# Mixer A's relative bias added by VectorE in float32 instead of by a TensorE product, and the first sequence's final norm in pieces

## The edit

In mixer A the two identity products of a unit with bias are left out, and one DVE addition puts the float32 table on the scores of both heads in PSUM, ahead of the exponential. The table keeps its float32 buffer: the constant is subtracted in place, and the next pair's table is loaded when a pair begins, where before each pair's load was issued with its own use. The final norm of the first sequence becomes a queue of 54 small items (loads, squares of a quarter, the sum with its root, scale and store of a quarter), and after each up product of the last FFN's second half, from step 6 on, one item is taken from it.

```diff
@@ -543,6 +543,12 @@
                     items.append(None)
             return [parts[0][0], parts[1][0]], items
 
+        def run(queue):
+            if queue:
+                f_ = queue.pop(0)
+                if f_:
+                    f_()
+
         def ffn_chain(specs, ready=False, after=None, extra=None):
             st = {}
             blocks = [(spec, b) for spec in specs for b in range(2)]
@@ -587,6 +593,8 @@
                 def fn(w):
                     for s in range(4):
                         up(w[0], j, s)
+                        if after is None:
+                            run(pend)
                 return fn
 
             def head_fn(w):
@@ -648,31 +656,55 @@
                         assert not pend
                 return fn
 
-            def final_fn(n):
-                def fn(_w):
-                    (f, src, srcR, dst, dstR, gcol, final), b = blocks[n]
-                    hold = {}
-
-                    sqb = reg('a', SQ0, 4096)
-                    sqb = (sqb[0].rearrange('p (c t) -> p c t', c=8), sqb[1])
-
-                    def ld(s):
-                        x3, xR = x_load(dst, dstR, b * 4 + s)
-                        hold[s] = ((cnt['xn'] - 1) % 2, x3, xR)
-
-                    def fin(s):
-                        sb = b * 4 + s
-                        k, x3, xR = hold[s]
-                        norm_core(x3, xR, 8, G_FINAL, x3, xR, float(D), sqb)
-                        dma(outT.rearrange('(c p) t -> p c t', p=128)[:, :, sb * 512:(sb + 1) * 512], x3,
-                            [xR], list(outR[sb]), 'fo%d' % k)
-                    ld(0)
-                    ld(1)
-                    for s in range(4):
-                        fin(s)
-                        if s + 2 < 4:
-                            ld(s + 2)
-                return fn
+            def final_items(n):
+                (f, src, srcR, dst, dstR, gcol, final), b = blocks[n]
+                out3 = outT.rearrange('(c p) t -> p c t', p=128)
+                hold = {}
+
+                def load(s):
+                    x3, xR = x_load(dst, dstR, b * 4 + s)
+                    k = (cnt['xn'] - 1) % 2
+                    qR = [AT('x', k * 4096 + q * 1024, 1024) for q in range(4)]
+                    for r in qR:
+                        r.lw = xR.lw
+                        r.rd = []
+                    hold[s] = (k, x3, qR)
+
+                def square(s, q):
+                    k, x3, qR = hold[s]
+                    if q == 0:
+                        hold['sq'] = [reg('a', SQ0 + i * 1024, 1024) for i in range(4)]
+                    sq, sqR = hold['sq'][q]
+                    sq3 = sq.rearrange('p (c t) -> p c t', c=2)
+                    sch.add('act', lambda e: e.activation(sq3, x3[:, 2 * q:2 * q + 2, :], AF.Square), [qR[q]], [sqR])
+
+                def total(s):
+                    ps, psR = P[7]
+                    for c in range(8):
+                        sq, sqR = hold['sq'][c // 2]
+                        MM(ps[:], ones[:], sq[:, c % 2 * 512:(c % 2 + 1) * 512], c == 0, c == 7, [sqR, onesR], [psR])
+                    rs, rsR = hold['rs'] = rstd[nxt('rstd', 2)]
+                    sch.add('act', lambda e: e.activation(rs[:], ps[:], AF.Ln, bias=epsc[:, 0:1], scale=1.0 / D),
+                            [psR, epsR], [rsR])
+                    sch.add('act', lambda e: e.activation(rs[:], rs[:], AF.Exp, scale=-0.5), [rsR], [rsR])
+
+                def scale(s, q):
+                    k, x3, qR = hold[s]
+                    sb = b * 4 + s
+                    rs, rsR = hold['rs']
+                    for c in (2 * q, 2 * q + 1):
+                        sch.add('dve', lambda e, c=c: e.scalar_tensor_tensor(
+                            x3[:, c, :], x3[:, c, :], gains[:, G_FINAL + c:G_FINAL + c + 1], rs[:],
+                            ALU.mult, ALU.mult), [qR[q], rsR, gR], [qR[q]])
+                    dma(out3[:, 2 * q:2 * q + 2, sb * 512:(sb + 1) * 512], x3[:, 2 * q:2 * q + 2, :],
+                        [qR[q]], [outR[sb][2 * q], outR[sb][2 * q + 1]], 'fo%d' % (k * 4 + q))
+
+                items = [partial(load, 0), partial(load, 1)] + [None] * 4
+                for s in range(4):
+                    items += [partial(square, s, q) for q in range(4)] + [None, None, partial(total, s)]
+                    items += [partial(scale, s, q) for q in range(4)]
+                    items.append(partial(load, s + 2) if s + 2 < 4 else None)
+                return items
 
             def tail_load(n, s):
                 (f, src, srcR, dst, dstR, gcol, final), b = blocks[n]
@@ -687,6 +719,7 @@
 
             def tail_fn(n):
                 def fn(w):
+                    assert not pend
                     (f, src, srcR, dst, dstR, gcol, final), b = blocks[n]
                     wt = list(w)
                     for i in range(4, 8):
@@ -754,7 +787,7 @@
                 for j in range(skip, NJ):
                     step([('f', f, 'in', j)], up_fn(j))
                     if spec[6] and b > 0 and j == 5:
-                        step([], final_fn(n - 1))
+                        step([], lambda _w, n=n: pend.extend(final_items(n - 1)))
                 if n == last:
                     step([('f', f, 'out', i) for i in range(4)], tail_fn(n))
                     break
@@ -770,12 +803,6 @@
                 step([], ahead)
                 for i in range(8):
                     step([('f', f, 'out', i)], down_fn(n, i))
-
-        def run(queue):
-            if queue:
-                f_ = queue.pop(0)
-                if f_:
-                    f_()
 
         def wo_tail(wt, slots, near, aos, src, srcR, dst, dstR, t0, bank, key):
             order = [(s_, i) for s_ in range(4) for i in range(8)]
@@ -846,7 +873,6 @@
                     p_, pR_ = reg('a', PT0 + k * 1024, 1024)
                     st['pT'].append((p_.rearrange('p (h t) -> p h t', h=2), pR_))
                 st['bias'] = [reg('s', k * 512, 512) for k in range(2)]
-                st['btb'] = [reg('a', BT0 + k * 512, 512) for k in range(2)]
             step([], setup)
 
             def proj_groups(a, w):
@@ -906,15 +932,20 @@
             def rng(r):
                 return (0, (r + 1) * 128) if r <= 3 else ((r - 4) * 128, 512)
 
+            def bias_load(a):
+                if a < 8:
+                    bt, btR = st['bias'][a % 2]
+                    dma(bt, bias_d[a], [], [btR], 'bias%d' % (a % 2))
+
             def bias_fn(a):
-                bk = a % 2
-                bt, btR = st['bias'][bk]
-                dma(bt, bias_d[a], [], [btR], 'bias%d' % bk)
-                btb, btbR = st['btb'][bk]
+                if a == 0:
+                    bias_load(0)
+                bias_load(a + 1)
+                bt, btR = st['bias'][a % 2]
                 for hh in range(2):
                     sch.add('dve', lambda e, hh=hh: e.tensor_scalar(
-                        btb[:, hh * 256:(hh + 1) * 256], bt[:, hh * 256:(hh + 1) * 256],
-                        cvec[:, 2 * a + hh:2 * a + hh + 1], None, ALU.subtract), [btR, cvR], [btbR])
+                        bt[:, hh * 256:(hh + 1) * 256], bt[:, hh * 256:(hh + 1) * 256],
+                        cvec[:, 2 * a + hh:2 * a + hh + 1], None, ALU.subtract), [btR, cvR], [btR])
 
             def scores(u):
                 if u >= len(units):
@@ -923,19 +954,19 @@
                 if u % NU == 0:
                     bias_fn(a)
                 (qT, qR), (kT, kR), _ = st['qkv'][a % 2]
-                btb, btbR = st['btb'][a % 2]
+                bt, btR = st['bias'][a % 2]
+                bt3 = bt.rearrange('p (h t) -> p h t', h=2)
                 kt = 4 * QB - 4 + r
                 c0, c1 = rng(r)
                 sp2, spRs = bank_pair(2 * (u % 2))
                 pT, pTR = st['pT'][u % 3]
                 for hh in range(2):
                     MM(sp2[:, hh, c0:c1], kT[:, kt * 128:(kt + 1) * 128],
-                       qT[:, hh, QB * 512 + c0:QB * 512 + c1], True, r < 3, [kR, qR], [spRs[hh]])
+                       qT[:, hh, QB * 512 + c0:QB * 512 + c1], True, True, [kR, qR], [spRs[hh]])
                 if r >= 3:
                     g0, g1, b0 = (c0, min(c0 + 256, 512), 0) if r >= 4 else (0, 128, 128)
-                    for hh in range(2):
-                        MM(sp2[:, hh, g0:g1], ident[:], btb[:, hh * 256 + b0:hh * 256 + b0 + (g1 - g0)], False, True,
-                           [identR, btbR], [spRs[hh]])
+                    sch.add('dve', lambda e: e.tensor_tensor(
+                        sp2[:, :, g0:g1], sp2[:, :, g0:g1], bt3[:, :, b0:b0 + g1 - g0], ALU.add), spRs + [btR], spRs)
                 sch.add('act', lambda e: e.activation(pT[:, :, c0:c1], sp2[:, :, c0:c1], AF.Exp), spRs, [pTR])
                 if r <= 3:
                     fill(pT[0:64, :, c1 - 64:c1], 0.0, [], [pTR])
```

## The computation

```python
def rms_norm(x, g):
    y = x * lax.rsqrt(jnp.mean(x * x, axis=-1, keepdims=True) + EPS)
    return y * g

# layer 0, mixer A: 16 heads of 64, chunks of 64 frames, a band of 576 keys
bias = rel_table[:, rel_idx].astype(jnp.float32)        # (H, CHUNK, BAND), distance clipped to +-128
s = jnp.einsum('bqhd,bkhd->bhqk', qc, kb).astype(jnp.float32) * scale + bias
p = jax.nn.softmax(s, axis=-1)
o = jnp.einsum('bhqk,bkhd->bqhd', p, vb)
...
# end of layer 1
h = h + 0.5 * swiglu(rms_norm(h, ffn2_norm[1]), ffn2_w_in[1], ffn2_w_out[1])
return rms_norm(h, final_norm)
```

## Where the time went without the edit

| | before |
|---|---|
| median of 2 runs | 5803.65 us (5800.52 to 5806.77) |
| profiled execution | 5784.88 us, span 5783.3 us |
| PE busy | 5482.0 us (95%) |
| DVE busy | 1734.9 us (30%) |
| ACT busy | 1620.6 us (28%) |
| chain that ended last | PE 85%, DVE 5%, DMA 4%, ACT 3%, issue 3% |

### Profiler output for the unedited kernel

How to read it: one execution, slowest core, us unless ns; L and a number is a source line. 1 busy time by engine, 2 the same in 40 slices (tenths; PEclk the granted TensorE clock), 3 DMA queues, 4 the chain that set the end, 5 groups by cost and what they waited for, 6 DMA issues and landing times.

```text
span 5783.3 us, 80638 instructions; the slowest of 8 cores (5773.2 to 5783.3 us)
## 1 busy us (share of the span) xinstructions
PE 5482.0 (95%) x29472; PEld 2622.1 (45%) x29472; DVE 1734.9 (30%) x2616; ACT 1620.6 (28%) x2253; POOL 253.7 (4%) x658
## 2 busy tenths in 40 slices
PE   7999999998998999999999999889888989998898
PEld 3444444664664444444444444334444444443343
DVE  2122123444444113112112112343343432132212
ACT  3111110563664111111111112244553441111211
POOL 0000001001000000000000000000000000000000
PEclk9999999999999999999999999999999999999999
DMA  5245235125127226326325424612451253264432
GB/s 128 38 111 140 37 78 139 26 59 168 23 59 200 38 54 169 66 45 159 85 42 143 104 40 116 170 40 70 121 150 44 63 155 82 40 156 111 117 55 88
DMA packets 236351, 539.04 MB, mean 93 GB/s; under 512 B 19648, under 2 KB 19648, under 8 KB 235968
## 3 DMA queue, kind: packets, MB, share of 16 engines
q1 hardware_dynamic: 190608, 360.82, 19.9%
q0 software_dynamic: 45360, 173.07, 17.8%
HBM read 597.80 MB, written 109.05 MB: 122 GB/s over the span
## 4 chain that ended last, share of the span: by engine, by line
PE 85%; DVE 5%; DMA 4%; ACT 3%; issue 3%; DVEq 0%; POOL 0%; SPq 0%; ACTq 0%; POOLq 0%
PE ps L394 85%; DVE arena L524 2%; ACT arena L939 1%; DVE arena L1336 1%; DMA xn<-xs 1%; DMA rr<-xs 1%; DVE arena L465 1%; DMA arena<-cosT 0%; DMA wbf<-wblob 0%; DVE arena L1189 0%; DMA xn<-xT 0%; DMA arena<-sinT 0%; ACT arena L504 0%; DMA rr<-xT 0%; DVE arena L798 0%
## 5 line engine op out<-in xcount | busy, mean ns | idle before, releaser
L394 PE MATMUL ps<-arena,wbf 128*128 128x512 bf16 x19616 | 4314.3, 380 | 73.3 <-DVE arena L798 17.4
L394 PEld LDWEIGHTS ps<-arena,wbf 128*128 128x128 bf16 x19616 | 1906.3, 98 | 2383.4 <-issue 148.7
L584 DVE TENSOR_TENSOR arena<-sg,ps 128x512 bf16<-128x512 f32 x704 | 484.0, 688 | 1939.7 <-PE ps L394 1875.9
L582 ACT ACTIVATE sg<-ps 128x512 f32<-128x512 f32 x704 | 420.2, 597 | 1962.4 <-PE ps L394 1957.7
L394 PE MATMUL ps<-arena 128*128 128x512 bf16 (+6 forms) x3936 | 788.9, 336 | 77.9 <-DVE arena L1058 26.5
L394 PEld LDWEIGHTS ps<-arena 128*128 128x128 bf16 (+1 forms) x3936 | 320.0, 97 | 417.0 <-issue 247.2
L939 ACT ACTIVATE arena<-ps 128x1024 bf16<-128x1024 f32 (+1 forms) x448 | 304.7, 701 | 393.4 <-PE ps L394 387.8
L1308 ACT ACTIVATE rr<-ps 128x1024 bf16<-128x1024 f32 (+1 forms) x320 | 285.4, 896 | 342.1 <-PE ps L394 340.3
L639 DVE SCALAR_TENSOR_TENSOR rr<-ps,rr 128x512 f32<-128x512 f32 x224 | 154.8, 691 | 753.0 <-PE ps L394 468.4
L524 DVE SCALAR_TENSOR_TENSOR arena<-xn,gains_sb,rstd 128x512 bf16<-128x512 f32 x448 | 335.7, 749 | 147.9 <-ACT rstd L515 113.3
L424 POOL DMA_DIRECT2D wbf<-wblob x302 | 160.2, 531 | 3972.4 <-PE ps L394 3904.5
(11 more groups left out here) (52 smaller groups left out, 1268.1 us busy)
## 6 DMA issues: line engine op xcount, KB each, us to landing
xn<-xs SPq DMA_DIRECT2D x56, 2048.0 KB, 14.6
wbf<-wblob POOLq DMA_DIRECT2D x210, 512.0 KB, 5.3
xs<-rr SPq DMA_DIRECT2D x236, 256.0 KB, 2.8
rr<-xs SPq DMA_DIRECT2D x172, 256.0 KB, 4.6
wbf<-wblob POOLq DMA_DIRECT2D x60, 704.0 KB, 7.4
arena<-xs SPq DMA_DIRECT2D x104, 256.0 KB, 5.4
xs<-arena SPq DMA_DIRECT2D x104, 256.0 KB, 4.3
rr<-xT SPq DMA_DIRECT2D x64, 256.0 KB, 4.1
```

The costliest lines, as they stand in the source:

```text
L394: sch.add('pe', lambda e: e.matmul(out, lhsT, rhs, start=start, stop=stop, skip_group_check=skip), rd, wr)
L582: sch.add('act', lambda e: e.activation(sgt[:], pg[:], AF.Silu), [pgR], [sgR])
L584: sch.add('dve', lambda e: e.tensor_tensor(av, sgt[:], pu[:], ALU.mult), [sgR, puR], [st['act'][s][1]])
```

## Forecast, written ahead of the run

PE was taken to bind mixer A, busy 38.8 of 40 us. 5804 us plus 64 for mixer A (waits for additions less removed products) minus 47 for the final norm gave about 5820 us, within 5768 to 5866.

## On the chip

The edit cost 0.68% of the run time.

The kernel became slower by a little: the ratio to the kernel before is 1.0068, with a 95% interval of 1.0043 to 1.0093, which is 39 us (25 to 54 us) of 5804. In some executions one die or both run at a lower granted clock and take some per cent longer; the ratios and execution times here leave those out. The profiled execution took 5844.52 us, with a span of 5843.0 us on the slowest core. In it two cores, 6 and 7, ran their first FFN, which the change doesn't touch, at a granted clock of 0.81 and then 0.89 of full speed; in those 200 us core 6 did 125 products fewer than core 5, at 0.216 us each an estimated loss of 27 us.

A forecast was written before the change was run, and what follows sets the result against it.

The forecast's parts named there:

- No change by the bound: Whole kernel: about 5820 us against 5804, within 5768 to 5866; chance of same 0.91, slower 0.06, faster 0.03.
- +64 - 47 = +17 us: Whole kernel: mixer A loses net 4 us a pair, 64 us in all, and the final norm gives back 47 us.
- The final norm gives 47 us: End of last FFN: of 54 us excess between two weight issues, 32 sums of squares (about 7 us) stay, the rest is hidden.
- The additions cost PE about 7 us a pair in waits: Mixer A: 304 DVE additions between scores and exponential make PE wait about 7 us more in each head pair.
- a narrow addition: Mixer A: a DVE addition narrower than 512 elements, put at 0.38 us.
- the handover to ACT: Mixer A: about 0.2 us for the handover, counted in the 0.6 to 0.9 us by which each addition lengthens the chain.
- the longer chain: Mixer A: each addition lengthens scores, addition, exponential by 0.6 to 0.9 us, only partly covered by PE's products.
- the queue behind the copies: Mixer A: part of PE's 7 us a pair, as an addition also queues behind the projections' copies on DVE.
- The products removed give 53 us of PE, 3.3 us a pair: Mixer A: bias products left out, 384 of 256 columns at 0.108 us and 224 of 128 at 0.054, over 16 pairs.
- rounding to 4 us a pair: Mixer A: net of about 7 us waits and about 3.3 us removed products, taken as +4 us a pair.
- the additions queue so badly: Mixer A: each of 19 units a pair costs another 0.4 us of PE, 120 us, giving 5940 us; slower had chance 0.06.
- the waits stay covered: Mixer A: if PE's waits stay covered, the time falls towards 5720 us; faster had chance 0.03.

## Review

### Why the prediction was right, and which of its terms was not

The main cause of the measured outcome, 39 us slower at a ratio of 1.0068 (1.0043 to 1.0093), is that mixer A's bias addition stands in series between the scores on PE and the exponential on ACT. Mixer A went from 830.6 to 915.2 us, and this outweighs the 47.3 us that the final norm gave. With the same additions made beside that chain (DVE as busy, 556 us; the exponential not waiting for them) mixer A took 831.7 us: 83.5 us of its 84.6 us growth go with the place of the addition. That the two nearly agree is in part chance: leaving the products out gave 36.0 us, and the additions beside the chain took 37.2 us of that back.

- *"No change by the bound", 5820 us, 5768 to 5866.* The time is 5804 times 1.0068, 5843 us: no change by 2%, within the range, on the slower side as the sum of +64 - 47 = +17 us said. On core 0 the sum was +84.6 - 47.3 = +37.3 us, over twice the net change forecast: the range was wide enough for a term that was off by 17 us.
- *The final norm gives 47 us, because ACT and DVE are nearly idle among the up products and only 32 sums of squares stay.* Right in mechanism and size: 275.2 us became 227.9 us, and with the norm in pieces alone the same stretch was again 227.92 us. Of its 16 steps, four are 1.7 us longer than 13.8, which are the sums.
- *The additions cost PE about 7 us a pair in waits.* Right in size: without any bias a pair takes 40.8 us, with the additions 48.0, a difference of 7.2 us, or 121 us in mixer A where the prediction had 112. Its parts were near: a narrow addition took 0.43 us for 0.38, the handover to ACT 0.15 for 0.2. The prediction named the longer chain first and the queue behind the copies second. The runs bear out that order, though they don't part the two cleanly: the additions beside the chain bring a pair to 42.7 us (1.9 us, for a fuller queue and for scores that still wait for an addition's end), and in the chain to 48.0 (5.3 us more). With the additions in the chain, shortening the copies on DVE by 75 us in mixer A took 1.9 us off a pair.
- *The products removed give 53 us of PE, 3.3 us a pair.* This term was too large. Without products and without additions mixer A is 36.0 us shorter than before, and a pair 2.0 us. The price of the products in the stream was right, but the prediction took all of it as gained. The products had stood between a unit's scores and the next products, while PE would have waited for an exponential anyway: its waits for exponentials were 22.0 us with the products and 38.0 us without. The difference, 16 us of 53, comes back as waiting. With 36 for 53 and 121 for 112 the sum is -36 + 121 - 47 = +38 us, beside the +37.3 measured. The prediction's own terms, -53 + 112 - 47, give +12; rounding to 4 us a pair made them +17.
- *The ways out: over 2% slower if the additions queue so badly that they cost another 120 us, near 5720 us if the waits stay covered.* Neither came: PE's waits grew, and the kernel stayed within 2%. The first is near at hand, though: the same work with the projection groups at other units took 992.7 us in mixer A, a ratio of 1.0218 (1.0193 to 1.0244). The cost hangs on which waits the other work happens to cover.

The clock isn't the cause for the pairs. Of the 83.5 us, PE's idle time makes 56.6; the other 26.9 are PE busy for longer with the same 5258 products, at a mean granted clock of 0.96 where it was 0.98 with the additions beside the chain. But this doesn't set the pace: of ten pairs of the changed kernel, four at a granted clock of 1.00 take 47.6 to 48.2 us and six at 0.96 take 47.8 to 48.4. The two stretches with a sequence's last pair and its output projections grew by 7.6 and 6.5 us, where a pair grew by 5.1; what the clock took of that wasn't separated.

### What to carry to other kernels

Price an instruction that moves to a less busy engine by the chain that it enters and the buffers that let the next unit start. A DVE addition of 0.43 to 0.70 us between a matmul and its exponential, made 19 times in a pair of 28 units, cost 5.3 us a pair more than the same addition beside that chain, although DVE was busy for only 30 of 48 us. And work taken off a busy engine is worth less than its busy time when it filled gaps (here 36 us for 53): leave it out altogether in one run, and the difference is what can be won. A serial piece like the norm, whose engines idle elsewhere, can give back nearly its whole wait when it is cut up and put among other work: here 47 of 54 us, all but its own products.

### What the runs showed of the hardware

PE's clock fell behind two short waits. In the changed kernel PE waited 1.55 and 1.52 us between 1578.9 and 1583.2 us, and then 16 matmuls that elsewhere take 3.62 us took 5.30. The windows show the granted clock at half, which is 1.2 GHz, for about 3 us:

```profile
1582.00:1583.40 1.40, 0.21 (x2) 0.22 (x3) 1.23 (x3) 1.40 (x2) 0.00 (x0) 1.00 1.00 236
1583.40:1584.40 1.00, 1.00 (x5) 0.43 (x3) 0.47 (x1) 0.83 (x2) 0.00 (x0) 0.51 0.32 121
1584.40:1585.40 1.00, 1.00 (x4) 0.30 (x2) 0.00 (x0) 0.90 (x2) 0.00 (x0) 0.50 0.00 0
1585.40:1586.40 1.00, 1.00 (x4) 0.33 (x3) 0.58 (x1) 0.31 (x1) 0.00 (x0) 0.50 0.00 0
1586.40:1587.40 1.00, 1.00 (x5) 0.44 (x4) 0.97 (x3) 0.07 (x1) 0.00 (x0) 0.79 0.00 0
1587.40:1588.40 1.00, 1.00 (x7) 0.46 (x5) 0.89 (x2) 0.53 (x1) 0.00 (x0) 1.00 0.00 0
```

It doesn't follow every such pair of waits: after 1.15 us before 1201.1 and 1.59 us before 1203.9 the same 16 matmuls took 3.62 us. The 1.7 us hardly lengthened the pair (48.07 us, beside 47.89 for the pair ahead at 1.00), so PE would else have waited for most of them.

An addition in float32 costs DVE nearly the same on PSUM, in place over two banks (697 ns for 512 elements, 429 for 256), as in SBUF (689 and 421). The Trainium skill, page "VectorE: DVE Perf Modes", section "The TRN2 errata — SBUF-src ops pay a fixed extra latency per instruction", gives (N + 151) / 0.96 ns for a float32 tensor_tensor addition; by it an estimate is 691 and 424 ns, and the trace agrees within 2%.
